# Moving the dense stages of two token groups to other places among the expert gathers

**Profile.** The page is one execution under the profiler, slowest core; times in us unless marked ns, Lnnn a source line. Parts: engine busy times, 40 slices in busy tenths (PEclk is TensorE's granted clock), DMA queues, the critical chain, the costliest instruction groups (busy, mean ns, idle before and its releaser), DMA issues.

```text
span 3594.4 us, 27569 instructions
## 1 busy us (share of the span) xinstructions
PE 2225.6 (62%) x8762; PEld 982.4 (27%) x8762; DVE 1991.6 (55%) x4736; ACT 351.2 (10%) x756; POOL 1954.5 (54%) x2064
## 2 busy tenths in 40 slices
PE   7998777956676687555676687555433333333354
PEld 4545534433232232222332332232100000000011
DVE  2213787665687864454587764454788644444300
ACT  1211122110101210000011210000001000000000
POOL 0001222236556565566656665567777777777775
PEclk9999987987788798767788898876655655555678
DMA  4244765779999999999999999999999999999998
GB/s 164 94 144 170 288 230 200 270 300 407 395 386 397 359 405 405 408 407 409 393 382 405 357 405 405 408 407 410 409 405 404 405 407 405 410 407 409 407 410 347
DMA packets 390047, 1279.01 MB, mean 356 GB/s; under 512 B 35280, under 2 KB 40400, under 8 KB 389904
## 3 DMA queue, kind: packets, MB, share of 16 engines
q0 software_dynamic: 295376, 1075.19, 75.9%
q1 hardware_dynamic: 88912, 181.61, 13.9%
q10 hardware_dynamic: 5616, 20.45, 1.4%
HBM read 1264.53 MB, written 12.58 MB: 355 GB/s over the span
## 4 chain that ended last, share of the span: by engine, by line
PE 31%; DMA 30%; POOL 15%; DVE 14%; issue 8%; ACT 1%; DVEq 0%; POOLq 0%; ACTq 0%; SPq 0%
DMA rows<-in_peer_v,indexT 23%; PE work L520 16%; POOL rows L506 15%; PE vsum L721 9%; DMA rows<-in_peer_u,index_of 7%; DVE rows L1275 5%; PE work L685 3%; PE work L514 1%; DVE arena L950 1%; DVE top_i L948 0%; DVE top_i L954 0%; DVE arena L1088 0%; ACT arena L759 0%; PE work L697 0%; DVE pick_i L948 0%
## 5 line engine op out<-in xcount | busy, mean ns | idle before, releaser
L1275 DVE CUSTOM_DVE_ANT_0 rows<-rows,hn_now 128x1024 f32<-128x1024 f32 x1024 | 1225.0, 1219 | 818.7 <-DMA rows<-in_peer_u,index_of 789.0
L506 POOL DMA_INDIRECT rows<-in_peer_u,index_of x1024 | 972.3, 950 | 1291.4 <-PE vsum L721 409.1
L721 PE MATMUL vsum<-rows,zcoef 128*32 128x512 f32 x4096 | 774.1, 894 | 1035.9 <-DMA rows<-in_peer_v,indexT 1034.4
L506 POOL DMA_INDIRECT rows<-in_peer_v,indexT x1024 | 976.0, 953 | 327.7 <-issue 292.0
L520 PE MATMUL work<-arena 128*128 128x512 f32 (+1 forms) x2176 | 964.4, 600 | 47.4 <-DVEq L1072 18.3
L721 PEld LDWEIGHTS vsum<-rows,zcoef 128*32 128x32 f32 x4096 | 153.9, 141 | 1557.1 <-issue 1552.2
L520 PEld LDWEIGHTS work<-arena 128*128 128x128 f32 x2176 | 419.2, 197 | 580.6 <-issue 549.5
L759 ACT ACTIVATE arena<-work 128x512 f32<-128x512 f32 (+1 forms) x256 | 150.3, 587 | 1469.6 <-PE work L520 515.6
L685 PE MATMUL work<-arena 128*128 128x256 f32 x1024 | 245.8, 401 | 9.7 <-issue 8.9
L685 PEld LDWEIGHTS work<-arena 128*128 128x128 f32 x1024 | 205.3, 204 | 66.9 <-issue 36.4
L514 PE MATMUL work<-const,arena 128*128 128x128 f32 x488 | 89.8, 346 | 204.0 <-DVE arena L1097 64.3
(11 more groups left out here) (137 smaller groups left out, 1207.2 us busy)
## 6 DMA issues: line engine op xcount, KB each, us to landing
arena<-in_w_in SPq DMA_DIRECT2D x44, 2048.0 KB, 13.0
arena<-in_peer_w_query SPq DMA_DIRECT2D x16, 2048.0 KB, 19.7
arena<-in_w_ret_branch SPq DMA_DIRECT2D x8, 2048.0 KB, 15.2
arena<-in_w_out SPq DMA_DIRECT2D x8, 2048.0 KB, 16.0
rows<-in_peer_u,index_of POOLq DMA_INDIRECT x1024, 9.0
rows<-in_peer_v,indexT POOLq DMA_INDIRECT x1024, 9.2
arena<-in_x SPq DMA_DIRECT2D x16, 512.0 KB, 19.7
arena<-in_w_att_branch SPq DMA_DIRECT2D x4, 2048.0 KB, 12.0
```

The source lines that it names most:

```text
L506: pool.indirect_dma_start(rows[:, n % RING], None, table, bass.IndirectOffsetOnAxis(ap=places, axis=0),).then_inc(row_landed[n % RING], 16)
L721: last = pe.matmul(vsum[half][32 * j:32 * j + 32, :], zcoef[:, j, i % 8], rows[:, n % RING, half * CW:(half + 1) * CW], start=(i == 0), st ...
L1275: dve.tensor_tensor_reduce(out=rows[:, n % RING], in0=rows[:, n % RING], in1=hn_now[:], scale=1.0, scalar=0.0, op0=ALU.mult, op1=ALU.add, ...
```

**Old kernel.**

| | before |
|---|---|
| median of 3 runs | 3596.61 us (3593.67 to 3596.91) |
| profiled execution, its own time | 3596.75 us |
| its span | 3594.4 us |
| PE / DVE / POOL / ACT busy | 62% / 55% / 54% / 10% |
| DMA, mean over the span | 356 GB/s |
| bytes by the gathers' queue | 1075.19 MB of 1279.01 MB |

**Task.**

```python
h = x + hybrid_mixer(rms_norm(x), ...)          # window attention + retention, 5 weight matrices
hf = rms_norm(h)
q = (hf @ w_query).reshape(T, 8, 2, 128)
s1, s2 = q[:, :, 0] @ sub_keys_1.T, q[:, :, 1] @ sub_keys_2.T       # per head, 128 scores each
v1, i1 = top_k(s1, 16); v2, i2 = top_k(s2, 16)
top_score, pick = top_k(all 256 sums v1 + v2, 16)                   # per head
expert_index = (i1 * 128 + i2) at pick;  gate = softmax(top_score)
a = einsum('td,thkd->thk', hf, peer_u[expert_index])                # 128 rows of peer_u per token
coef = gate * gelu(a)
h = h + einsum('thk,thkd->td', coef, peer_v[expert_index])          # 128 rows of peer_v per token
out = rms_norm(h)
```

**Modification.** The fronts of groups 1 and 2 are given new places, counted in u units; group 3 and the order of u and v units stay as they were (the rewritten loop gives the same order of units; only the split of group 3's LATE stages is now written out, at nearly the same places).

| | EARLY | LATE, query and keys | LATE, selection |
|---|---|---|---|
| group 1 before | 2 to 28 | 28 to 76, all 35 in even steps | (the same) |
| group 1 after | 14 to 52 | 52 to 57 | 57 to 78 |
| group 2 before | 44 to 92 | 92 to 140, all 35 in even steps | (the same) |
| group 2 after | 57 to 92 | 92 to 108 | 108 to 140 |

```diff
--- before.py
+++ after.py
@@ -76,9 +76,8 @@
 QN = 4
 NU = SLOTS // QN
 LAG = 3
-EARLY_AHEAD = 84
-LATE_AHEAD = 36
-LATE_INTO = 12
+
+FRONT_AT = {1: (14, 52, 57, 78), 2: (57, 92, 108, 140)}
 
 
 DENSE = ()
@@ -94,21 +93,12 @@
 
 
     total = TILES * NU
-    timed = [(a, 0, ("u", a // NU, a % NU)) for a in range(total)]
-    first = [t for t in ROWED if t < 6]
-    count = len(first) * NU
-    for k in range(count):
-        if not DENSE:
-            tau = NU + LAG + k
-        elif k < count - 16:
-            tau = NU + LAG + (192 - NU - LAG) * k / (count - 16)
-        else:
-            tau = 192 + 2 * (k - count + 16)
-        timed.append((tau + 0.5, 1, ("v", first[k // NU], k % NU)))
-    for k in range(2 * NU):
-        timed.append((7 * NU + LAG + k + 0.5, 1, ("v", 6 + k // NU, k % NU)))
-    timed.sort()
-    units = [u for _, _, u in timed]
+    units = []
+    for a in range(total + NU + LAG):
+        if a < total:
+            units.append(("u", a // NU, a % NU))
+        if a >= NU + LAG:
+            units.append(("v", (a - NU - LAG) // NU, (a - NU - LAG) % NU))
     at = {u: p for p, u in enumerate(units)}
     front = {}
 
@@ -127,8 +117,10 @@
     spread([("front", 0, s) for s in LATE[12:]], 0, 22)
     for g in range(1, GROUPS):
         u0 = 2 * g * NU
-        spread_units([("front", g, s) for s in EARLY], max(2, u0 - EARLY_AHEAD), u0 - LATE_AHEAD)
-        spread_units([("front", g, s) for s in LATE], u0 - LATE_AHEAD, u0 + LATE_INTO)
+        e0, l0, k0, l1 = FRONT_AT.get(g, (u0 - 84, u0 - 36, u0 - 20, u0 + 12))
+        spread_units([("front", g, s) for s in EARLY], e0, l0)
+        spread_units([("front", g, s) for s in LATE[:12]], l0, k0)
+        spread_units([("front", g, s) for s in LATE[12:]], k0, l1)
     out = [("front", 0, s) for s in EARLY] + [("load", 0, 0)]
     before = {t: at[("v", t, 0)] - 2 for t in ROWED}
     for p, (kind, tile, i) in enumerate(units):
```

**Outcome.**

| | before | after |
|---|---|---|
| median of 4 runs | 3596.76 us (3593.67 to 3598.41) | 3639.60 us (3633.48 to 3640.72) |
| span of the profiled execution | 3594.4 us | 3638.8 us |
| PE / DVE / POOL busy, us | 2225.6 / 1991.6 / 1954.5 | 2181.8 / 1989.7 / 1948.5 |
| bytes moved | 1279.01 MB | 1279.01 MB |
| DMA, mean over the span | 356 GB/s | 351 GB/s |

A forecast was written before the change was run, and what follows sets the result against it. It took DMA to bound the kernel from 840 us on, with gain only from 360 to 840 us: 25 to 50 us of idle DMA gone, less 10 us for the denser stretch, about -30 us, hence 3566 us, range 3535 to 3598.

The forecast's parts named there:

- DMA bounds the kernel from 840 us on: From 840 us on, DMA share 1.03 and 405 GB/s, so nothing to gain; only 360 to 840 us, 145 us idle DMA.
- The ring full of u rows that DVE had not multiplied: From 360 to 840 us POOL waits 249.3 us for DVE's products, DVE being held by group 0's selection and group 1's EARLY.
- the place just behind them: Unit 35, which the prediction expected to come 60 to 80 us earlier.
- PE was said to be at 72 to 95% up to 840 us: From 360 to 840 us, group 0's selection and group 1's EARLY were said to keep PE at 72 to 95%.
- that lead: Unit 35 60 to 80 us earlier, about 50 us of DMA still owed for weights; 25 to 50 us idle DMA gone.
- I take 10 us more there: Extra cost of the denser stretch of selection and EARLY; such an overlap had cost 7 us at 1200 us before.
- its way to the slower side: Units 52 to 92: selection and EARLY bind DVE and PE, in-order waits stop the ring; 50 us idle, 3612 us; slower 0.11.
- the gain set against it, 35 us: Idle DMA gained by the change in the slower case, against some 50 us coming back between units 52 and 92.

**Why the prediction was wrong.**

The change was forecast to make the kernel 30 us faster (3566 us) and made it 43 us slower (3639.6 us, 1.0117 times the time before).

**What held.** DMA bounds the kernel from 840 us on, and only idle DMA can be won or lost: the bytes missing in equal stretches up to 2520 us make 45 us, and the span is 44.4 us longer. The ring full of u rows that DVE had not multiplied held the start back, and moving group 1's front away from it helped: POOL's wait for the products from 360 to 840 us fell from 249.3 to 190.1 us, and the 133 u rows done by 815 us are done by 736 us, 79 us earlier, where 60 to 80 us were forecast for the place just behind them. (PE was said to be at 72 to 95% up to 840 us; from 720 us on it was at 61%, 72.8 of 120 us. Nothing in the sum rests on that.)

**Mis-sized: what that lead is worth.** It was put at 25 to 50 us, out of a lead of 60 to 80 us with 50 us owed for some 20 MB of weights not yet fetched. That subtraction gives only 10 to 30 us, so 15 to 20 us of the forecast gain came from a slip in the sum. By 840 us the gathers were 21.2 MB ahead (52 us at 407 GB/s) and all other transfers 16.0 MB behind (39 us); from 360 to 840 us DMA moved 5.3 MB more, which is 13 us, as the corrected subtraction allows. From 400 to 480 us PE now had nothing at all to do, and DVE, busy for 74 of 80 us with group 0's selection and the products, still let DMA idle (263 GB/s). And little or nothing of the 13 us was kept: with group 2 in its new places, the kernel took 3616.3 us with group 1's front unmoved and 3617.3 us with it moved and its selection at the old pace. With group 2 in its new places but EARLY at its old pace, the same move of group 1 gave 3611.7 in place of 3617.3 us, 6 us that lie within the spread of the runs.

**The step that failed: "I take 10 us more there".** That was the price of the dense stretch, units 52 to 92, where group 1's selection (now 21 units long) and group 2's EARLY (35 units in place of 48) stand side by side. It was sized by 7 us, what the old overlap cost in one window of 120 us; with the two windows before that one (shares 0.99 and 1.01) it was 14 us. Measured from 1040 to 1560 us: 353 GB/s in place of 395, 21.8 MB, 54 us. The two jobs pressed together are the main cause of the slower time: 28 of the 43 us come back when group 1's selection and group 2's EARLY both have their old pace, and the loss of that stretch falls from 54 to 22 us. The runs price it: with the selection alone put back to its old pace (31 units) the kernel took 3617.3 us, 22 us less; with group 2's EARLY alone put back to its old pace (47 units), 3626.4 us, 13 us less; with both, 3611.7 us, 28 us less.

The mechanism is not that one engine is full: from 1030 to 1355 us DVE was busy for 76% and PE for 71%. It is how the two in-order queues, DVE's and PE's, lock into each other. A softmax step of EARLY on DVE stands behind a head's pick, its index, four u rows and the next head's top; PE stands for it (17.5 us in the case shown at 1250 us), the v sums behind it are late, and POOL, whose ring of 13 rows lasts DMA for 17 us, waits for a free buffer (183.8 us of waits on PE from 1040 to 1560 us, 111.4 us before). When group 2's EARLY was put wholly behind the selection, DMA ran at 400 GB/s beside the selection although DVE was busier (87%), and at 384 GB/s beside an EARLY just as dense; together they had given 333 GB/s. So neither one's work by itself is the cause, but the two side by side at the new pace. PE's waits for anything but gathered rows, from 1040 to 1560 us, follow: 59 us before, 118 us after, 87 us with the selection at its old pace, 104 us with group 2's EARLY at its old pace, 74 us with both. The prediction named this danger as its way to the slower side, at 3612 us, with the right mechanism, and its 50 us of idle DMA are near the 54 us measured, partly by luck, as 22 us of them stay with both paces restored; the gain set against it, 35 us, was 13. It gave slower only 0.11.

**What it left out: group 2 starts 13 units later.** The forecast has no term for it. With group 1 as it was and group 2's EARLY only moved from units 44 to 92 to units 57 to 104, at its old pace, the kernel took 3617.3 us, and with it pressed into 57 to 92, 3616.3 us: some 20 us in either case, but not lost in the same places. With the old pace DMA moved 5.7 MB less than before from 1040 to 1560 us and 6.0 MB less from 1560 to 2160 us; with EARLY pressed, 9.4 and 1.2 MB less. So these are two sums that come out alike, and not one price. The first of the two kernels also presses group 2's query and keys from 16 units into 4, which cost some 3 us there.

The lock described above does not explain the rest of the first kernel's loss: its selection and EARLY overlap for 19 units where the kernel before had 31, and PE's waits for anything but gathered rows are 60 us, as before. One reading fits the rows: from 840 to 1040 us DMA was near its limit anyway (396 GB/s before, 408 with group 2 later), so front work done there cost only 2.4 MB, 6 us; PE's busy time there fell from 130 to 87 us of 200, and the work went to stretches that then lost more. But units 108 to 139, where the stages had hardly moved, took some 10 us more (425 us in place of 415, each read to 5 us), so how stages of different engines fall beside each other may count too. Neither was tested, and the cause of this part stays open.

In sum, by one way of taking the change apart, 19 us belong to group 2's new places and 22 us to group 1's selection pressed beside it; the 1 to 2 us left are within the noise.

**What to carry to other kernels.**

Where transfers bound the kernel, price a move by the transfers it leaves idle in each stretch, those that receive the work and those that lose it. Work in a stretch in which transfers are near their limit and the engines have room was cheap here (6 us for 43 us of PE work), and moving it away may cost more than it brings. Two streams of stages with dependencies across engines, each harmless alone, can stall a ring of buffers when interleaved in the same in-order queues; compare single waits with what the ring holds (here up to 17.5 us and 17 us) and add up the waits of the engine that frees buffers (118 us in place of 59), as mean busy shares of 71% and 76% don't show it. The longest wait by itself says little: it was still 17.1 us with both paces restored. What an overlap costs at one pace says little of a denser one: put at 7 and 10 us, it cost 28 us more than at the old paces.

**What the runs showed of the hardware.**

PE's clock fell with its work: with PE idle from 400 to 480 us of the changed kernel the granted clock is 0.50 of full speed (1.2 of 2.4 GHz), and from 640 to 680 us, with PE busy for 37.5 of 40 us, it is 1.00.

```profile
400.00:480.00 80.00, 0.00 (x0) 0.00 (x0) 74.14 (x224) 0.69 (x3) 34.63 (x38) 0.50 0.73 263
640.00:680.00 40.00, 37.48 (x123) 18.88 (x124) 23.77 (x38) 12.26 (x30) 14.94 (x15) 1.00 0.72 270
```

The Trainium skill, in "TensorE: Matmul & The Clock Gate", section "What's actually happening", says that "the default state is throttled, and activity releases the throttle"; by that rule the trace agrees. It did not set the outcome: the mean granted clock was 0.79 after and 0.77 before, and PE's busy time over the whole run went down, from 2225.6 to 2181.8 us, while the kernel became slower.
